# Cross-attention of a decoder step: the prompt's scores between the two groups of sample keys, and four more places for memory tiles

## What was changed

Four more places (6 to 9) for memory tiles lie in `work`, where the query projection's input is; a request for one of them waits in addition until the last block of that projection has been computed. A table replaces the modulo: tiles 0 to 9 go to places 0 to 9, tiles 10 to 13 to places 0 to 3 (keys of half 0), tiles 14 and 15 to places 6 and 7 (keys of half 1). On PE, the halves of the sample scores become s_scores(0) and s_scores(1), with scores(1) and turn(0) between them, and the later steps shift; DVE and ACT follow: group 1's softmax, and on ACT the copies of turn(0), now stand ahead of the sample softmax. Six semaphores of the earlier stage become one, `prep_pe`, raised at the same matmuls.

```diff
 XC = 2
+XW = 4
+MEM_PLACES = [0, 1, 2, 3, 4, 5, 6, 7, 8, 9, 0, 1, 2, 3, 6, 7]
...
-            s = (n - (TILE[kind, 0, "k", 0] if kind.startswith("mem") else n0)) % (NC + XC)
+            s = MEM_PLACES[n - TILE[kind, 0, "k", 0]] if kind.startswith("mem") else (n - n0) % (NC + XC)
...
-        cfull = [S(f"cache_full{s}") for s in range(NC + XC)]
+        cfull = [S(f"cache_full{s}") for s in range(NC + XC + XW)]
...
             s = PLACE[n]
+            if s >= NC + XC:
+                return swork[:, (s - NC - XC) * 2048:(s - NC - XC) * 2048 + 2048]
...
                     pool.wait_ge(S("pa_pv"), 32)
+                if s >= NC + XC:
+                    acc_done(pool, acc_of(f"xq{kind[3]}", 7))
...
-            act.wait_ge(S("prep_small"), 1)
+            act.wait_ge(S("prep_pe"), 1)
...
                 x_exp(0)
+                x_evac(0)
+                x_exp(1)
                 act.wait_ge(S("xs_max"), l + 1)
                 act.activation(xsp, ps[:, 1, 0:256], ACT.Exp, bias=xsm[:, 1:2], scale=SX,
                                accum_out=xsm[:, 2:3]).then_inc(S("xs_exp"), 1)
-                x_evac(0)
-                x_exp(1)
                 act.wait_ge(S("xs_tr"), l + 1)
                 act.activation(xst, ps[:, 0, 256:512], ACT.Copy).then_inc(S("xs_trc"), 1)
-                s_copy(0)
                 x_evac(1)
                 x_exp(2)
-                s_out(0)
+                s_copy(0)
                 x_evac(2)
                 x_exp(3)
+                s_out(0)
                 s_copy(1)
...
                 x_soft(0)
+                x_soft(1)
                 dve.wait_ge(S("mk_used"), 8 * (l + 1))
...
-                x_soft(1)
+                x_soft(2)
                 s_copy(0)
-                x_soft(2)
+                x_soft(3)
                 s_out(0)
-                x_soft(3)
                 s_copy(1)
...
-                scores(0)
-
-                pe.wait_ge(S("xq_apart"), l + 1)
-                for e in range(2):
+                def s_scores(e):
                     mks = [tile_in(pe, f"mem{l}", 2 * q + e, "k", 0) for q in range(4)]
...
+                scores(0)
+
+                pe.wait_ge(S("xq_apart"), l + 1)
+                s_scores(0)
                 scores(1)
                 turn(0)
+                s_scores(1)
+                scores(2)
                 pe.wait_ge(S("xs_norm"), l + 1)
...
                 last.then_inc(S("xs_tr"), 1)
+                turn(1)
                 pe.wait_ge(S("xs_trc"), l + 1)
                 s_values(0)
-                scores(2)
-                turn(1)
-                s_turn(0)
                 scores(3)
                 turn(2)
+                s_turn(0)
                 s_values(1)
```

More of the change, by code:

```diff
@@ L773, in _ @@
             act.wait_ge(S("zeroed"), 1)
-            act.wait_ge(S("prep_small"), 1)
+            act.wait_ge(S("prep_pe"), 1)
             act.activation(kcp, ps[:, 0, 0:32], ACT.Copy).then_inc(S("prep_ready"), 1)
-            act.wait_ge(S("prep_small"), 2)
+            act.wait_ge(S("prep_pe"), 2)
             act.activation(vcp4, ps[:, 5, :].rearrange("p (q n) -> p q n", q=4), ACT.Copy).then_inc(S("prep_ready"), 1)
             for v in range(2):
-                act.wait_ge(S("prep_v"), v + 1)
+                act.wait_ge(S("prep_pe"), 2 + v + 1)
                 act.activation(vnat[:, v, :, :].rearrange("p k n -> p (k n)"), ps[:, 1 + v, :],
                                ACT.Copy).then_inc(S("prep_ready"), 1)
-            act.wait_ge(S("prep_new"), 1)
+            act.wait_ge(S("prep_pe"), 5)
             act.activation(vnew[0:TS, :], ps[0:TS, 3, 0:256], ACT.Copy).then_inc(S("prep_ready"), 1)
@@ L790, in _ @@
             for k in range(2):
-                act.wait_ge(S("pc_tr"), k + 1)
+                act.wait_ge(S("prep_pe"), 7 + k + 1)
                 act.activation(pct[:, k, :], ps[:, k, :], ACT.Copy).then_inc(S("pc_trc"), 1)
@@ L1219, in _ @@
             for hb in range(2):
-                dve.wait_ge(S("grow_mm"), 1)
+                dve.wait_ge(S("prep_pe"), 7)
                 link(dve.tensor_tensor(grw, ps[:, 0, 64 + 32 * hb:88 + 32 * hb], C("headmask"), ALU.mult))
                 link(dve.tensor_reduce(grow[:, hb, :], grw.rearrange("p (h r) -> p r h", r=3), AXX, ALU.add))
-            dve.wait_ge(S("pc_sc"), 1)
+            dve.wait_ge(S("prep_pe"), 6)
             for k in range(2):
@@ L1706, in _ @@
             pe.wait_ge(S("means_ready"), 1)
-            mm(ps[:, 0, 0:32], wcmp_sb[:, 0, :], mp, True, True).then_inc(S("prep_small"), 1)
+            mm(ps[:, 0, 0:32], wcmp_sb[:, 0, :], mp, True, True).then_inc(S("prep_pe"), 1)
             for q in range(4):
                 last = mm(ps[:, 5, q * P:q * P + P], mv4[:, q, :], wcmp_sb[:, 1, :], True, True)
-            last.then_inc(S("prep_small"), 1)
+            last.then_inc(S("prep_pe"), 1)
             for v, chunk_ in enumerate((VSL, VWI)):
@@ L1713, in _ @@
                     last = pe.transpose(ps[:, 1 + v, k * P:k * P + P], big[:, chunk_, k * P:k * P + P], ident)
-                last.then_inc(S("prep_v"), 1)
+                last.then_inc(S("prep_pe"), 1)
             for k in range(4):
@@ L1718, in _ @@
                 last = pe.transpose(ps[0:TS, 3, v * P:v * P + P], big[:, chunk_, TP:T], ident)
-            last.then_inc(S("prep_new"), 1)
+            last.then_inc(S("prep_pe"), 1)
             pe.wait_ge(S("prep_ready"), 1)
@@ L1727, in _ @@
                           kcp[rows, :], True, True)
-            last.then_inc(S("pc_sc"), 1)
+            last.then_inc(S("prep_pe"), 1)
             pe.wait_ge(S("gates_ready"), 1)
@@ L1731, in _ @@
                 last = mm(ps[:, 0, 64 + 32 * hb:88 + 32 * hb], C(f"rep{hb}")[0:TS, :], gtok[0:TS, :], True, True)
-            last.then_inc(S("grow_mm"), 1)
+            last.then_inc(S("prep_pe"), 1)
             pe.wait_ge(S("prep_ready"), 5)
@@ L1737, in _ @@
                 if hd % 4 == 3:
-                    last.then_inc(S("pc_tr"), 1)
+                    last.then_inc(S("prep_pe"), 1)
             pe.wait_ge(S("pc_trc"), 2)
```

## The computation

```python
def cross_attend(h, mk, mv, wq, wo):
    b, t, _ = h.shape
    q = (h @ wq).reshape(b, t, XATTN_HEADS, XATTN_HEAD_DIM)
    o, _ = gqa_attend(q, mk, mv, True)
    return o.reshape(b, t, D_MODEL) @ wo
...
        mk, mv = memory_kv(mem_prompt, mem_norm_gain[li], w_xk[li], w_xv[li])
        xp = xp + rmsnorm(cross_attend(rmsnorm(xp, gn[2]), mk, mv, w_xq[li], w_xo[li]), gn[3])
        xs = xs + rmsnorm(cross_attend(rmsnorm(xs, gn[2]), cache_mem_k[li], cache_mem_v[li], w_xq[li], w_xo[li]), gn[3])
```

## The kernel as it stood

| | |
|---|---|
| median of three runs | 2060.88 us |
| profiled execution, its own time | 2063.55 us |
| its span, first to last instruction | 2061.5 us |
| granted clock of TensorE, mean | 0.947 |
| PE, PEld, DVE, ACT, POOL busy | 90%, 81%, 49%, 34%, 12% |
| chain that ended last: PE, DVE, DMA, ACT | 77%, 12%, 5%, 4% |
| HBM read over the span | 244.89 MB, 125 GB/s with the writes |

### Its profile

How to read it: one execution, slowest core, us unless ns; L and a number is a source line. 1 busy time by engine, 2 the same in 40 slices (tenths; PEclk the granted TensorE clock), 3 DMA queues, 4 the chain that set the end, 5 groups by cost and what they waited for, 6 DMA issues and landing times.

```text
span 2061.5 us, 31823 instructions
## 1 busy us (share of the span) xinstructions
PE 1845.8 (90%) x13423; PEld 1672.8 (81%) x13423; DVE 1001.9 (49%) x1405; ACT 694.6 (34%) x1155; POOL 254.8 (12%) x231
## 2 busy tenths in 40 slices
PE   5997997668897989999999899898979799999995
PEld 3786675448886679999999889897957699999994
DVE  6894784334563346444422394837432654444123
ACT  2113453344342433222222235644224432222221
POOL 2330001222120021000000012022110300000001
PEclk9997898889999989999999989999999899999997
DMA  5895003763364212222222212244451122222221
GB/s 219 333 366 204 1 1 143 286 245 134 103 214 189 77 62 72 89 84 92 81 86 94 82 62 80 87 164 153 155 223 42 58 86 82 92 82 89 85 94 52
DMA packets 59655, 254.73 MB, mean 124 GB/s; under 512 B 10224, under 2 KB 10624, under 8 KB 45904
## 3 DMA queue, kind: packets, MB, share of 16 engines
q1 hardware_dynamic: 40320, 135.39, 19.9%
q0 software_dynamic: 14656, 109.53, 13.6%
q10 hardware_dynamic: 4576, 8.34, 1.1%
HBM read 244.89 MB, written 12.68 MB: 125 GB/s over the span
## 4 chain that ended last, share of the span: by engine, by line
PE 77%; DVE 12%; DMA 5%; ACT 4%; issue 1%; POOL 0%; SPq 0%; ACTq 0%; POOLq 0%; DVEq 0%
PE ps L1592 73%; DVE work L1111 3%; PE ps L1843 2%; DVE big L1172 1%; PE ps L1760 1%; DVE work_r L1133 1%; DVE rinv L1095 1%; DVE wring_r L1125 1%; ACT whi L683 1%; DMA mc<-in_slck,idx 1%; DVE x L1114 1%; DMA mc<-in_memv 1%; DMA mc<-in_memk 1%; DMA big<-in_slck,idx 1%; ACT work L856 1%
## 5 line engine op out<-in xcount | busy, mean ns | idle before, releaser
L1592 PE MATMUL ps<-work_r,whi 128*128 128x272 f32 x4352 | 762.7, 293 | 47.8 <-ACT work_r L695 27.5
L1592 PEld LDWEIGHTS ps<-work_r,whi 128*128 128x128 f32 x4352 | 633.7, 191 | 62.0 <-issue 40.9
L1592 PE MATMUL ps<-work_r,wring_r 128*128 128x272 f32 x2432 | 512.8, 293 | 0.0
L683 ACT ACTIVATE whi<-wring 128x1024 fp32r<-128x1024 f32 (+1 forms) x232 | 242.3, 1045 | 791.8 <-PE ps L1592 789.4
L1125 DVE TENSOR_TENSOR wring_r<-wring,whi 128x1024 fp32r<-128x1024 f32 (+1 forms) x232 | 283.4, 1224 | 438.0 <-ACT whi L683 437.9
L1592 PEld LDWEIGHTS ps<-work_r,wring_r 128*128 128x128 f32 x2432 | 388.9, 193 | 0.0
L1592 PE MATMUL ps<-mc_r,whi 128*128 128x272 f32 x1216 | 242.8, 289 | 0.0
L1592 PE MATMUL ps<-big_r,whi 128*128 128x272 f32 (+1 forms) x960 | 198.3, 294 | 13.9 <-DVE wring_r L1125 13.9
L1592 PEld LDWEIGHTS ps<-mc_r,whi 128*128 128x128 f32 x1216 | 188.9, 190 | 0.0
L1592 PEld LDWEIGHTS ps<-big_r,whi 128*128 128x128 f32 x960 | 155.5, 196 | 15.2 <-DVE wring_r L1125 15.1
L1592 PE MATMUL ps<-mc_r,wring_r 128*128 128x272 f32 x704 | 145.9, 289 | 0.0
(11 more groups left out here) (296 smaller groups left out, 2022.3 us busy)
## 6 DMA issues: line engine op xcount, KB each, us to landing
wring<-w_ffn SPq DMA_DIRECT2D x88, 512.0 KB, 3.5
mc<-in_memk POOLq DMA_DIRECT2D x16, 1024.0 KB, 8.0
mc<-in_memv POOLq DMA_DIRECT2D x16, 1024.0 KB, 7.9
wring<-w_down SPq DMA_DIRECT2D x32, 512.0 KB, 3.5
wring<-w_w_out SPq DMA_DIRECT2D x16, 512.0 KB, 4.1
wring<-w_mk SPq DMA_DIRECT2D x16, 512.0 KB, 3.4
wring<-w_mv SPq DMA_DIRECT2D x16, 512.0 KB, 4.0
wring<-w_xq SPq DMA_DIRECT2D x16, 512.0 KB, 4.1
```

Of the source, the lines that this page charges most:

```text
L683: act.activation(dst, src, ACT.Copy).then_inc(S("w_hi"), 1)
L1592: return pe.matmul(out, lhsT, rhs, start=start, stop=stop, **kw)
```

## A guess before measuring

TensorE was taken to bound the kernel, its work broken twice by DMA waits. Gains of 16.04 + 15.92 less 2 x 0.5 made 31.0 us; 2063.55 became 2032.6, and 2030 us at the runs' median; range 2026 to 2038.

## On the chip

New time over old: 0.9848, so faster.

| | before | changed |
|---|---|---|
| median, us | 2060.82 (2058.00 to 2062.21, 4 runs) | 2029.27 (2027.03 to 2034.44, 4 runs) |
| profiled execution, us | 2063.55 | 2034.44 |
| first scores to values, layer 0 and 1, us | 51.17, 51.05 | 36.37, 36.30 |

The ratio is 0.9848, with a 95% interval from 0.9832 to 0.9864: 31.6 us less between the medians; 2030 was forecast, 2029.27 measured. The profiled pair differs by 29.1, of which the two cross-attentions make 14.80 + 14.75 = 29.55; the stretch between them is 1.35 longer (809.30 to 810.65), within what it varies by in the later profiles of the changed kernel (808.7 to 812.0).

The account below looks back on a forecast made before the run.

Parts of the forecast that it names:

- The wait and its source: Cross-attention: PE waits 7.74 and 3.13 us in layer 0 for memory tiles, requested only once earlier scores release their places.
- two of the signs that the prediction named: Cross-attention: no DMA in its chain if right; a PE wait for memory values before s_values if wrong.
- The sum of steps, 35.13: First scores to values in the new order: 35.13 us if PE never waits and keeps its clock, against 51.17.
- The clock: TensorE's granted clock stays 1.00; some 1.5 us (second-half scores) and 1.8 (first values) of low-clock time saved in layer 0.
- Handovers, 0.5 a layer: PE's waits for ACT and DVE between prompt steps: 0.5 us a layer, from a range of 0 to 2.3.
- The nearest row, 0.52: The old order's 0.52 us wait at turn(3), from which the cost of 0.5 a layer was taken.
- The data, margins of 2.5 and 1.8: Value tiles 11 and 15 land at t = 17.9 and 27.7, before their uses at 20.38 and 29.52.
- the block: The output projection's 512 KB block, on the same DMA engines as the first tiles, taking up to 1.2 us.
- The rival of late tiles: Ten tiles flow slower than bursts of four; last tiles 1.3 to 2.8 us late, low clock follows; 2039 us, chance 0.08.
- The rule that spoke against it: About 358 GB/s from HBM per core: ten tiles take 29.3 us, not 24.5; second values wait some 3 us a layer.
- The slower rival: At s_values(1), GpSimd's queue with up to eight tiles pending falls below half its rate; 2074 us at half rate, chance 0.03.
- the late requests: GpSimd still issues tiles 6 to 9 at t = 7.6, so second-half scores wait; 2043 us, chance 0.03.

Follow-up runs that it names:

- the places alone: The changed kernel with PE, ACT and DVE in the old order of steps; 2047.86 us, ratio 0.9922 to the kernel before.
- the order alone: The changed kernel with the old six places and requests, keeping the new order of steps; 2057.00 us, ratio 0.9971 to the kernel before.
- the 16 cross-attentions above: Two layers in each of four executions of the changed kernel and four with the output projection's fourth weight block requested later; four of sixteen waited for values.
- the filled kernel: The kernel before with 15 unread matmuls in its first wait and 5 before its first values; 2055.82 us, ratio 0.9967.
- SP's block moved out: The changed kernel with the output projection's fourth weight block requested only after the sample values were read; 2028.33 us, ratio 0.9826 to the kernel before.
- the kernel with twelve: The changed kernel with key tiles 4 and 5 too requested only after the query projection, twelve tiles in one stretch; 2043.37 us in one run.

## Looking back

### Why the prediction was right

*The wait and its source.* Right in the main. The two transfers that stood in the chain are out of it, with waits of 7.86 and 3.13; the places alone shorten the first wait, the order alone fills it, neither takes it away. But two of the signs that the prediction named went against it in the profiled execution: a DMA still stands in the chain, that of the last value tile, and PE waits for value tiles, 0.70 and 0.83.

*The sum of steps, 35.13.* Too long by 0.57: with no wait the same steps take 34.56, in 12 of the 16 cross-attentions above. For some steps I took the instructions' own span, whose end overlaps the next step: by 0.07 for each half of the sample scores and values (3.59 and 3.57 from start to start), by 0.16 for the sample probabilities' transposes; turn(2) and s_turn(0) together take 1.84 where I took 1.94.

*The clock.* Right in kind and nearly in size: 1.5 and 1.8 in layer 0 were reckoned into the sum, and the filled kernel got 2.9 back. The granted clock is 1.00 throughout the stretch.

*Handovers, 0.5 a layer.* Wrong: 0. No prompt step waited, though the margins were 0.1 to 1.1. The nearest row, 0.52, came from an order with less between a group's scores and its transposes.

*The data, margins of 2.5 and 1.8.* Wrong by about their size. The last tile landed at t = 30.58 (669.49 - 638.91) and not at 27.7. All of that was lost at the start: the queue began at t = -0.35 and not -0.7, the first 5 us ran at 331 GB/s, the block's bytes among them, where I took 429 with 1.2 us set aside for the block, and the second tile landed at t = 10.76 where I had 7.8. From there on tiles landed about 2.48 us apart, as reckoned (2.45). It cost nothing in half of the layers and 1.5 to 1.8 in the others, 0.8 on the mean. The rival of late tiles, given 0.08, named the place; but the stretch was not slower in full flow, only at its start, and its low clock did not follow: a wait of 0.70 left the next step at 1.00.

That the total came out so close is in part luck, since the misses nearly cancel: steps and handovers were put 0.57 and 0.5 a layer too high, and 0.8 of waits was left out. Over the eight cross-attentions of the changed kernel the mean is 35.42 us, 15.6 less than before, 31.3 in both layers: the predicted 31.0.

*The rule that spoke against it.* Behind their first 6 us the DMA engines ran at 422 to 427 GB/s for 14 us on end in every one of these stretches. The Trainium skill (DMA: Bandwidth & Descriptors, Specifications) gives about 358 GB/s for HBM per core, as half of a stack's 716; the trace disagrees with that as a bound for one core alone, now over ten tiles as before over four. On the collision the same page (Issuing engines are not separate DMA queues) says that transfers of all engines run on the same 16 DMA engines and interleave; the trace agrees as far as it goes: with SP's block moved out, PE waited for none of GpSimd's tiles in eight of eight cross-attentions.

*The slower rival and the late requests.* Neither: GpSimd issued at t = -0.35, and with up to seven tiles under way, nine in the kernel with twelve, the rate did not fall (422 to 427 GB/s).

### What to carry to other kernels

When an engine's queue waits for data, consider two things apart: when the transfer may be requested (which place it waits for) and what independent work stands between the request and the use; here each alone gave 15 and 6 us, both together 31. Add up the bytes that then flow in one stretch against the time until the last of them is needed, and keep some 2 us free beside another queue's transfer, for here the last tile's landing varied by 2.2 us from one execution to the next (28.58 to 30.82). A wait costs more than its length where TensorE idles in it: here the lower clock behind two waits made about a fifth of the gain.

### What the runs showed of the hardware that was not expected

The start of a burst has no one rate: in the stretch from 1 to 6 us after the first scores the same requests, beside the same 512 KB of another queue, moved at 308 to 331 GB/s three times and at 397 to 424 five times in the changed kernel, even in the two layers of one execution (412 and 308), and at 361 and 367 in the kernel with the places alone; behind that every one ran at 422 to 427.

The granted clock did not always fall with a wait: behind 3.55 us of idling the second half's scores of the reordered kernel took 3.75 us at 1.00, and in its other layer, behind 3.45 us at the same place, they took 6.42 at 0.56; behind 2.67 us the first values of the kernel with the places alone took 5.3 at 0.68:

```profile
659.40:664.70 5.30, 5.29 (x33) 1.30 (x33) 1.16 (x1) 0.00 (x0) 0.00 (x0) 0.68 1.00 417
```
